# Encoder block on 8 cores: bias-table pieces of two attention tiles converted singly over more units, and pooling projections of tiles 1 to 3 redistributed

**Trace summary.** The page is one execution under the profiler, slowest core; times in us unless marked ns, Lnnn a source line. Parts: engine busy times, 40 slices in busy tenths (PEclk is TensorE's granted clock), DMA queues, the critical chain, the costliest instruction groups (busy, mean ns, idle before and its releaser), DMA issues.

```text
span 1735.5 us, 39388 instructions; the slowest of 8 cores (1720.1 to 1735.5 us)
## 1 busy us (share of the span) xinstructions
PE 1677.0 (97%) x13896; PEld 869.8 (50%) x13896; DVE 998.9 (58%) x1907; ACT 821.6 (47%) x1219; POOL 125.2 (7%) x202
## 2 busy tenths in 40 slices
PE   7999999999999899989999989999999999999998
PEld 3444544444555555655666554444444444444443
DVE  5444454433476666766777655655665566556654
ACT  4356656421466855767777742322332333332332
POOL 0130121112000000000000030000000000000000
PEclk9999999999999999999999999999999999999999
DMA  9799689644546676566433579552455245633421
GB/s 276 249 241 314 200 272 242 221 137 154 162 112 168 177 201 160 160 161 159 154 124 98 135 230 246 164 167 83 128 153 170 92 120 149 176 107 110 137 97 62
DMA packets 163814, 289.21 MB, mean 167 GB/s; under 512 B 70627, under 2 KB 92643, under 8 KB 155047
## 3 DMA queue, kind: packets, MB, share of 16 engines
q1 hardware_dynamic: 110167, 155.04, 31.5%
q0 software_dynamic: 37184, 95.66, 19.3%
q10 hardware_dynamic: 16272, 35.99, 6.6%
HBM read 194.90 MB, written 100.90 MB: 170 GB/s over the span
## 4 chain that ended last, share of the span: by engine, by line
PE 83%; issue 4%; DMA 4%; ACT 3%; DVE 3%; SPq 2%; ACTq 0%; DVEq 0%; POOL 0%; POOLq 0%
PE bankpair L433 19%; PE bankpair L950 10%; PE bankpair L624 9%; PE bankpair L407 9%; PE bankpair L380 9%; PE bankpair L592 9%; PE bankpair L927 7%; PE bankpair L1062 4%; PE bankpair L1031 4%; ACT sb_PT L1037 2%; SPq L479 2%; PE bankpair L1050 1%; PE bankpair L368 1%; DMA sb_X<-xall 1%; PE bankpair L571 1%
## 5 line engine op out<-in xcount | busy, mean ns | idle before, releaser
L1037 ACT ACTIVATE sb_PT<-bankpair 128x1024 bf16<-128x1024 f32 (+1 forms) x368 | 319.0, 921 | 157.7 <-PE bankpair L1031 111.2
L433 PE MATMUL bankpair<-sb_Wo,sb_MIX 128*128 128x512 bf16 x1536 | 336.8, 381 | 3.1 <-DVE sb_MIX L417 2.9
L433 PEld LDWEIGHTS bankpair<-sb_Wo,sb_MIX 128*128 128x128 bf16 x1536 | 150.9, 98 | 187.1 <-issue 8.3
L1043 DVE TENSOR_TENSOR sb_PT<-sb_PT,sb_FT 128x1024 bf16<-128x1024 bf16 (+1 forms) x264 | 174.8, 666 | 111.7 <-ACT sb_PT L1037 109.1
L950 PE MATMUL bankpair<-sb_Wz,sb_HT 128*128 128x512 bf16 x768 | 195.2, 382 | 3.0 <-ACT sb_PM L980 2.8
L927 PE MATMUL bankpair<-sb_HT,sb_Wq 128*128 128x512 bf16 x768 | 196.0, 384 | 1.9 <-DVE sb_QT L217 1.7
L624 PE MATMUL bankpair<-sb_Wv,sb_HT 128*128 128x512 bf16 x816 | 185.7, 381 | 5.7 <-DVE sb_Wv L217 3.3
L592 PE MATMUL bankpair<-sb_HT,sb_Wk 128*128 128x512 bf16 (+1 forms) x832 | 184.3, 375 | 0.0
L380 PE MATMUL bankpair<-sb_HT,sb_Wg 128*128 128x512 bf16 x768 | 181.5, 379 | 0.0
L441 ACT ACTIVATE sb_junk<-sb_Y 128x1024 bf16<-128x1024 f32 x48 | 50.7, 1057 | 266.2 <-DVE sb_Y L436 266.2
L407 PE MATMUL bankpair<-sb_HT,sb_Wg 128*128 128x512 bf16 x768 | 167.7, 379 | 0.0
(11 more groups left out here) (104 smaller groups left out, 1741.8 us busy)
## 6 DMA issues: line engine op xcount, KB each, us to landing
sb_X<-xall SPq DMA_DIRECT2D x51, 512.0 KB, 8.2
sb_XR<-xall SPq DMA_DIRECT2D x48, 512.0 KB, 3.7
y<-sb_O POOLq DMA_DIRECT2D x48, 512.0 KB, 3.2
sb_HT<-hT_s SPq DMA_DIRECT2D x23, 1024.0 KB, 6.3
sb_KR<-kT_s SPq DMA_DIRECT2D x14, 1024.0 KB, 7.5
sb_UW<-u_s SPq DMA_DIRECT2D x54, 256.0 KB, 8.0
kT_s<-sb_KTs POOLq DMA_DIRECT2D x13, 1024.0 KB, 9.0
v_s<-sb_Vs POOLq DMA_DIRECT2D x49, 260.0 KB, 4.5
```

The lines of the kernel that those rows point to most:

```text
L433: S.op('tensor', lambda e, po=po, kc=kc, cg=cg, j=j: e.matmul(banks[po][:, :], MIX[:, kc, j * 128:(j + 1) * 128], Wo[kc // 4][:, kc % 4, c ...
L1037: S.op('scalar', lambda e: e.activation(out=PT[ps][0:nk, bi, :, 0:n].rearrange('p (a b) q -> p a b q', a=2), in_=bank2[sp][0:nk, :].rearra ...
L1043: S.op('vector', lambda e: e.tensor_tensor(out=PT[ps][0:nk, bi, :, 0:n], in0=PT[ps][0:nk, bi, :, 0:n], in1=bl['E'](hs), op=ALU.mult), read ...
```

**Starting point.**

- time, median of 3 runs: 1737.92 us (1737.47 to 1740.21)
- profiled execution: time: 1737.08 us
- profiled execution: span of the slowest core, core 6: 1735.5 us
- spans of the 8 cores: 1720.1 to 1735.5 us
- TensorE matmul busy: 1677.0 us (97%)
- VectorE busy: 998.9 us (58%)
- ScalarE busy: 821.6 us (47%)
- attention stage on core 6, roughly: 432 to 1036 us

**Computes.**

```python
def mixer_layer(x, ...):
    h = rms_norm(x, norm_g)
    u, g_pool, q, k, v, g_na = jnp.split(h @ w_in, splits, axis=-1)
    pool_out = pool_mixer(u, w_pool, pool_scale) * silu(g_pool)
    na_out = neighborhood_attention(q, k, v, rpb, meta_bias) * silu(g_na)
    return x + concat([pool_out, na_out]) @ w_out
# in neighborhood_attention, one row r of the 64-wide grid, 8 x 16 keys around each query:
bias = rpb[:, rowoff][:, :, coloff]
s_grid = einsum('bqhd,bkqjhd->bhqkj', q_r, k_r) * scale + bias
p = softmax(concat([s_meta, s_grid], axis=-1))
```

**Modification.** Two things are altered, and no arithmetic. In `FILL`, the 26 z groups of tiles 1 to 3 are dealt out as 5, 6 and 15 instead of 8, 8 and 10; the q groups stay where they were, 8 in tile 1 and 8 in tile 2. In `xplan`, the pieces for tile 4 (`st_` 1) and tile 13 (`st_` 3) are handled one at a time: tile 4's at every second unit from unit 6 to 30 (before: two at a time, every second unit from 16 to 28), tile 13's at every fourth unit from 48 to 96 (before: two at a time, every second unit from 56 to 68). Tile 5's pieces (`st_` 2) stay in pairs.

```diff
-                FILL = {0: zg(0) + qg(1), 1: zg(1) + qg(2), 2: zg(2) + qg(3), 3: zg(3) + zg(NCH, 0, 2), 4: qg(4)}
+                FILL = {0: zg(0) + qg(1), 1: zg(1, 0, 5) + qg(2), 2: zg(1, 5) + zg(2, 0, 3) + qg(3), 3: zg(2, 3) + zg(3) + zg(NCH, 0, 2), 4: qg(4)}
...
                 xplan = {}
                 u0 = lambda t, s=0, G=0: 8 * t + 2 * s + G
-                for k in range(7):
-                    for st_, ub in ((1, u0(2)), (3, u0(7))):
-                        xplan[ub + 2 * k] = ([2 * k - 2, 2 * k - 1] if k else [], (st_, [2 * k, 2 * k + 1] if k < 6 else []))
+                for k in range(13):
+                    for st_, ub in ((1, u0(1) - 2 + 2 * k), (3, u0(6) + 4 * k)):
+                        xplan[ub] = ([k - 1] if k else [], (st_, [k] if k < 12 else []))
```

**Effect.** The edit saved 0.51% of the run time.

| | before | after |
|---|---|---|
| time, median of 9 runs each | 1737.84 us | 1729.70 us |
| ratio, with its 95% interval | | 0.9949 (0.9934 to 0.9964) |
| profiled execution: time | 1737.08 us | 1733.96 us |
| profiled execution: span of the slowest core | 1735.5 us (core 6) | 1732.4 us (core 4) |
| spans of the 8 cores | 1720.1 to 1735.5 us | 1715.0 to 1732.4 us |

The kernel became faster by 0.51%, by the ratio. One of the nine runs after, of 1973.18 us with the cores of one die at a clock of 0.83 to 0.85, counts in the median but not in the ratio. The first view is the windows of the kernel after, on its slowest core, core 4; the columns are those of the earlier trace rows.

A forecast was written before the change was run, and what follows sets the result against it. TensorE was taken to set the attention stage's pace. Idle of 7.3, 5.1 and 2.1 us, 13.3 us above the undisturbed, was about half counted: 7 us gained, so 1731 us, range 1722 to 1738.

The forecast's parts named there:

- 13.3 us of idle TensorE above the undisturbed: TensorE's idle time at 567 to 616, 740 to 790 and 790 to 840 us, beyond 0.4 us each; about half counted as gain.
- first mechanism: From 740 to 800 us TensorE waited 6.1 us for the scores' exponential while pairs held ScalarE; single pieces halve each hold.
- the two windows: 740 to 790 and 790 to 840 us, read as holding 5.1 and 2.1 us of idle TensorE.
- the longer lead of the new plan: Single pieces four units apart give each transfer twice as long to land; ScalarE had stood 2.03 and 0.65 us for transfers.
- The step that failed: Tile 3, 567 to 616 us: ScalarE sets the pace with 10 filler groups; 15 give TensorE work; 7.3 us idle there.
- counter-case: Tile 2: chunk 3's input, asked for later, lands late; TensorE stands, clock drops, 8 to 10 us, 1740 us; slower 0.10.
- nothing is added: Claim that the change adds no work anywhere in the kernel; no size given.

**Why the prediction came out right, and where it was wrong.**

The prediction was 1731 us (1722 to 1738), from 13.3 us of idle TensorE above the undisturbed, of which half was taken as the gain. Measured were 1729.70 us, a ratio of 0.9949 (0.9934 to 0.9964). The total was right in part by luck: tiles 7 and 8 gave more than half of their idle time, tiles 1 to 3 gave nothing, and the two errors cancelled.

**The main cause: tile 13's table pieces, in pairs, held up ScalarE in tiles 7 and 8.** The prediction had this as its first mechanism, and it held. Tiles 7 and 8 took 94.0 us together before and 87.3 us after, as a mean over the 8 cores, and TensorE's wait there for the exponential of the scores fell from 4.4 to 0.1 us per core. With the single pieces alone and the old filler the two tiles took 87.1 us and the kernel was at 0.9937 of before (0.9915 to 0.9959), no less than the full change gained. A pair and its loads had kept ScalarE from other work for 1.86 us, a single piece 0.52 us. The size was too low: the two windows, on the slowest core, held 7.2 us of idle TensorE and half of all idle time was counted, while the tiles gave 6.7 us as a mean. The Trainium skill's page "Perfetto Trace Analysis", section "Optimizing Scalar/DVE Operations", says that where ScalarE isn't saturated but causes bubbles on other engines, breaking its instructions up may allow work to be completed sooner. This trace shows the case, with ScalarE busy 35.53 of 50 us from 740 to 790 before, but not the remedy: each piece's instruction kept its size, 0.63 us, and only the pairs were broken up.

**Late transfers were a small part.** The prediction read 2.03 us of waiting for a piece's transfer on the slowest core and gave the longer lead of the new plan a part of the gain. Over all cores ScalarE waited only 0.7 us each for pieces in tiles 7 and 8, where 6.7 us were lost; cores 1 and 2 waited for none and took 94.3 and 94.0 us there, the mean being 94.0. The slowest core, core 6, waited 2.7 us and took 97.6. What a pair costs is time on ScalarE: 1.86 us with no other work done, of which 0.51 us is a halt, because the next loads have to wait for the very buffers being read; a single piece took 0.52 us. With pairs spread to one per tile, each still cost about 0.6 us, half of the 1.2 us of before, so both the pair and the spacing count. With single pieces at the old rate, one in each unit, tiles 7 and 8 took 90.8 us, but there each load again followed the exponential that read its buffer, and a piece held ScalarE for 1.16 us. How much of it is the halt at the loads stays open: with the loads moved to SyncE's queue the transfers came late (6.7 us of waiting per core) and hid it.

**The step that failed: that ScalarE sets the pace in tile 3 because that tile has only 10 filler groups.** With the single pieces alone, and those 10 groups, tile 3 fell from 42.9 to 39.3 us and tile 2 from 49.4 to 47.5. The holes there were for the most part made by tile 4's pairs of pieces, just as in tiles 7 and 8; a busy ScalarE, 39.94 of 49 us, was taken for a limit, and with the single pieces alone it was as busy, 40.96 of 49 us. With the redistributed filler alone the kernel was at 1.0027 of before (0.9988 to 1.0066), and no run shows a gain from moving the filler.

**The wait of the counter-case came true, on every core, and cost less than it was priced at.** The prediction named the late request for chunk 3's input as its strongest way to a slower kernel and priced it at 8 to 10 us. After the change all 8 cores waited in tile 2, 2.6 to 6.2 us, and the granted clock fell on each of them (a mean of 0.93 from 518 to 567 us on seven, 0.97 on the eighth), which on core 4 cost about 2.5 us more, by the estimate from its 5.04 us at half clock. Tiles 1 to 3 so took 139.9 us, as before (139.8), where single pieces alone bring them to 134.3. With two more groups of work between request and use the wait went on seven cores of eight, tiles 1 to 3 took 135.3 us, and the kernel was at 0.9910 of before (0.9892 to 0.9927): the wait had eaten most of what the pieces gave there. The prediction had the transfer late because it is asked for late. It was also slow: 11.2 to 14.9 us from issue to landing, against 5.1 to 7.1 us at its old place. The "nothing is added" of the prediction was right for work, and wrong for waits.

All 14 attention tiles together fell by 6.0 us as a mean over the cores of one execution each; in the same two executions the mean span fell by 4.3 us and the time by 3.1 us, while the medians of nine runs fell by 8.1 us. So the tiles place the gain, but they don't add up to the 8.1 us, and the difference is not placed.

**What to carry to other kernels.**

Work that sits in the queue of an engine with spare time should come in small pieces, far apart; holds of 1.86 us at every second unit, on an engine busy 35.53 of 50 us, were enough to stop TensorE. That the next load should go into a buffer that has been free for a while fits these runs, but was not shown by itself. When work is moved between tiles, look for the requests that hang on it: here moving the last use of a buffer by three groups moved the next load into a stretch where it took twice as long, and it came too late. Judge the gap by the transfer's time at its new place. And before a hole is put down to a busy engine, look at what stood in that engine's queue just ahead of the wait.

**What the runs showed of the hardware that was not expected.**

The same load of chunk 3's input took 5.2 us on core 4 in the middle of tile 1 and 12.5 us at the start of tile 2, while the DMA engines moved 257 and 252 GB/s.

A single wait of 3.09 us on TensorE cost more than itself: the eight matmuls of line 927 behind it ran at the lower clock, four of them in 1.87 to 1.90 us where four take 1.04 us at the full one. The granted clock was 0.50 for the 5.04 us behind the wait, by estimate a loss of 2.5 us. The Trainium skill's page "TensorE: Matmul & The Clock Gate", section "HAM oscillation — how this bites in real kernels", tells of waits for a transfer after which work starts at the lower clock; this trace agrees, with 0.50 behind the wait. With two more groups of work between request and use, the 1.2 us wait that remained on core 3 left the clock at 1.00 over the same window:

```profile
518.00:567.00 49.00, 46.69 (x630) 27.58 (x627) 32.59 (x76) 34.12 (x42) 1.67 (x2) 1.00 0.58 146
```
